# Filling TensorE's waits with products that nothing reads, gathering the first expert round from split rows, and reordering the first FFN tiles

**Trace summary.** How to read it: one execution, slowest core, us unless ns; L and a number is a source line. 1 busy time by engine, 2 the same in 40 slices (tenths; PEclk the granted TensorE clock), 3 DMA queues, 4 the chain that set the end, 5 groups by cost and what they waited for, 6 DMA issues and landing times. The chain is left out here.

```text
span 2210.9 us, 35894 instructions
## 1 busy us (share of the span) xinstructions
PE 2090.8 (95%) x14294; PEld 1909.1 (86%) x14294; DVE 1250.9 (57%) x1844; ACT 933.5 (42%) x1507; POOL 140.8 (6%) x226
## 2 busy tenths in 40 slices
PE   7999898899999998999979899998999999999996
PEld 5777666699999998999967789996899999999994
DVE  1342552633323336566779957645567666766777
ACT  0032440422112214334377746425465665656554
POOL 2001220000000000000012200001100000000012
PEclk9999999999999998999979989998999999999998
DMA  5116674483222311122266632215576786777682
GB/s 155 58 62 209 193 220 143 187 320 99 85 64 77 111 33 56 57 81 76 72 176 195 181 106 67 77 58 171 184 265 223 252 258 234 242 244 260 223 287 107
DMA packets 288982, 340.81 MB, mean 154 GB/s; under 512 B 10727, under 2 KB 243479, under 8 KB 288811
## 3 DMA queue, kind: packets, MB, share of 16 engines
q1 hardware_dynamic: 276262, 293.38, 42.0%
q0 software_dynamic: 12096, 45.16, 5.4%
q10 hardware_dynamic: 504, 0.60, 0.1%
HBM read 292.04 MB, written 47.06 MB: 153 GB/s over the span
## 5 line engine op out<-in xcount | busy, mean ns | idle before, releaser
L1529 PE MATMUL ps<-xgs,blk_hi 128*128 128x384 f32 x1232 | 243.6, 336 | 2.7 <-DVE xgs L2786 2.7
L2391 DVE TENSOR_TENSOR fw_l<-ring,fw_h 128x1024 fp32r<-128x1024 f32 (+1 forms) x60 | 79.9, 1331 | 260.2 <-ACT fw_h L1779 260.2
L1529 PEld LDWEIGHTS ps<-xgs,blk_hi 128*128 128x128 f32 x1232 | 218.4, 189 | 3.6 <-issue 3.0
L1779 ACT ACTIVATE fw_h<-ring 128x1024 fp32r<-128x1024 f32 (+1 forms) x60 | 68.8, 1146 | 322.6 <-PE ps L1218 285.3
L2781 DVE TENSOR_TENSOR blk_lo<-arena,blk_hi 128x2048 fp32r<-128x2048 f32 (+1 forms) x96 | 193.0, 2017 | 12.2 <-ACT blk_hi L2013 12.2
L1531 PEld LDWEIGHTS ps<-xgs,blk_lo 128*128 128x128 f32 x1408 | 182.1, 191 | 0.0
L1531 PE MATMUL ps<-xgs,blk_lo 128*128 128x192 f32 x1408 | 181.9, 271 | 0.0
L2013 ACT ACTIVATE blk_hi<-arena 128x2048 fp32r<-128x2048 f32 (+1 forms) x96 | 162.2, 1699 | 27.5 <-DMA arena<-in_moe_w 27.3
L885 PE MATMUL ps<-xT,ring 128*128 128x288 f32 x640 | 158.9, 412 | 2.8 <-DVEq L2180 1.9
L885 PEld LDWEIGHTS ps<-xT,ring 128*128 128x128 f32 x640 | 123.1, 193 | 37.6 <-DVEq L2180 2.0
L1545 PE MATMUL ps<-blk_hi,hs 128*128 128x512 f32 x528 | 150.1, 392 | 0.0
(11 more groups left out here) (533 smaller groups left out, 4073.7 us busy)
## 6 DMA issues: line engine op xcount, KB each, us to landing
arena<-in_moe_w SPq DMA_DIRECT2D x72, 1024.0 KB, 5.4
ring<-in_moe_w SPq DMA_DIRECT2D x48, 1024.0 KB, 5.3
ring<-in_ssd_w_in SPq DMA_DIRECT2D x48, 512.0 KB, 4.6
ring<-in_ffn_w SPq DMA_DIRECT2D x44, 512.0 KB, 5.2
ring<-in_cache_k SPq DMA_DIRECT2D x64, 256.0 KB, 3.0
arena<-in_cache_v SPq DMA_DIRECT2D x48, 256.0 KB, 3.0
arena<-in_moe_w SPq DMA_DIRECT2D x24, 512.0 KB, 3.8
sorted_x<-ring POOLq DMA_DIRECT2D x1, 10752.0 KB, 33.6
```

Of the source, the lines that this page charges most:

```text
L1529: mmul(o[:, 0:2 * CAP], wh[:, k, :], xgs[:, k, :, :].rearrange("p u n -> p (u n)"), start=(k == 0), stop=False)
L1779: f(fw_h[:, n % RAW, 0:K, :], ring[:, m % RAW, 0:K, (n % 2) * P:(n % 2 + 1) * P], ACT.Copy).then_inc(w_hi, 1)
L2391: tt(fw_l[:, n % RAW, 0:K, :], ring[:, m % RAW, 0:K, (n % 2) * P:(n % 2 + 1) * P], fw_h[:, n % RAW, 0:K, :].bitcast(F32), ALU.subtract).th ...
```

**Starting point.**

| what | value |
|---|---|
| median of 3 runs | 2205.14 us (2204.73 to 2210.22) |
| the profiled execution | 2212.46 us |
| its span, first to last instruction | 2210.9 us |
| busy: PE, PEld, DVE, ACT, POOL | 2090.8, 1909.1, 1250.9, 933.5, 140.8 us |
| mean granted TensorE clock | 0.974 |

**Task.**

```
x = layer_norm(alpha * x + even_mixer(x))   # attention and a gated linear recurrence, one projection in, one out
x = layer_norm(alpha * x + swiglu(x))       # dense FFN, width 2816
x = layer_norm(alpha * x + ssd_mixer(x))    # state-space mixer, chunks of 128
x = layer_norm(alpha * x + moe_swiglu(x))   # router: top 2 of 8 experts, expert width 1408

def moe_swiglu(x, router, w1, w3, w2):
    logits = (x @ router).astype(F32)
    top_v, top_i = lax.top_k(logits, TOP_K)
    gates = jax.nn.softmax(top_v, axis=-1)
    for e in range(N_EXPERTS):
        g_e = jnp.sum(jnp.where(top_i == e, gates, 0.0), axis=-1)
        out = out + g_e[..., None] * swiglu(x, w1[e], w3[e], w2[e])
```

**Patch.** Three things are done.

1. `keep_clock(n, bank)` issues n plain float32 products of `ident` with four copies of itself (512 columns) into a PSUM bank that nothing reads. It stands in seven places: 7 before x arrives, 8 after `layer_norm(0)`, 8 after the step-size bias behind `layer_norm(1)`, 8 after `pre_cb(0)`, 2 after the last state of the mixer's loop, 4 after `layer_norm(2)`, 4 after the last token rows. At the start, `ident` is made first on POOL with a signal of its own, the sample rows of x are loaded first, ACT copies out every second tile of x, and banks are renumbered so that the first projection unit no longer waits for the copies of the parameters.
2. The first round's tokens: ACT copies the rows `xt` into an fp32r high part `xt_h` in two halves of columns, DVE makes the low part (`xt_l`, `xt_l2`), and TensorE multiplies both by `first_hot`, now fp32r, into eight banks (80 records of 192 columns instead of 40 products of two records). ACT copies all eight banks to `xgs`. The space of slots 4 and 5 is used for this, so blocks 4 and 5 of the first round are loaded after these products (SP waits for `xg_tr`). On ACT `blk_round(0, 1)` and `(0, 2)` stand between these copies and the router's exponential behind them; on DVE the gates move behind three `blk_rest`, and the scaling of `xt` by alpha moves from before the rounds into tiles 3 to 5 of the last round.
3. In the FFN's first pair the high-x products of the third block (first of pair `n == 1`) are issued before the low-x products, and its low-x products together with those of the first two blocks.

The diff, cut to its core (index lists of semaphore names and the renumbered parameter copies are left out, indentation is reduced):

```
@@ -300,10 +300,12 @@
+xt_h, xt_l = split_at("xt_h", 0, 5, D), split_at("xt_l", 5 * D, 3, D)
+xt_l2 = nc.alloc_sbuf_tensor_at("xt_l2", [P, 2, D], F32R, offset=ring_base + 4 * 8192)
...
-first_hot = at(18048, 5, CAP)
+first_hot = split_at("first_hot", 18048, 5, CAP)
@@ -357,6 +359,7 @@
+xt_lo, xf_mm = sem("xt_lo"), sem("xf_mm")
@@ -508,9 +511,9 @@
+sp.dma_start(xin[0:NS, NCH, :], I["x_sample"].rearrange("b t d -> (b t) d")).then_inc(in_x, 16)
...
-sp.dma_start(xin[0:NS, NCH, :], I["x_sample"].rearrange("b t d -> (b t) d")).then_inc(in_x, 16)
@@ -658,7 +661,7 @@
-for b in range(NSLOT):
+for b in range(NSLOT - 2):
@@ -671,6 +674,9 @@
+sp.wait_ge(xg_tr, 1)
+for b in range(NSLOT - 2, NSLOT):
+    moe_block(0, 0, b)
@@ -707,7 +713,9 @@
-pool.memset(ident[:], 0.0)
+sel = pool.affine_select
+link(pool.memset(ident[:], 0.0))
+sel(out=ident[:], in_=ident[:], compare_op=ALU.not_equal, fill=1.0, base=0, pattern=[[-1, P]], channel_multiplier=1).then_inc(const_ok, 1)
@@ -724,8 +732,6 @@
-sel = pool.affine_select
-sel(out=ident[:], in_=ident[:], compare_op=ALU.not_equal, fill=1.0, base=0, pattern=[[-1, P]], channel_multiplier=1)
@@ -890,6 +896,12 @@
 def part(c, i=0, k0=0, nk=KD):
...
+def keep_clock(n, bank):
...
+    wide = ident[:].unsqueeze(1).broadcast_to([P, 4, P])
+    for _ in range(n):
+        mmul(ps[:, bank, :].rearrange("p (r c) -> p r c", r=4), ident[:], wide, start=True, stop=True)
@@ -934,27 +946,39 @@
+def x_copied(k):
...
+    if k % 2:
+        pe.wait_ge(act_step.sem, act_step[f"x{k}"])
+    else:
+        pe.wait_ge(x_up, k // 2 + 1)
...
+keep_clock(7, 3)
...
-        pe.wait_ge(x_up, k - 3)
-    b = 2 * (k % 4)
+        x_copied(k - 4)
+    b = 2 * ((k + 2) % 4)
...
-pe.wait_ge(x_up, KD)
+x_copied(4)
+x_copied(5)
...
+x_copied(6)
+x_copied(7)
+pe.wait_ge(const_ok, 2)
@@ -1171,6 +1195,7 @@
 layer_norm(0)
+keep_clock(8, 6)
@@ -1187,7 +1212,13 @@
-for j in range(2):
+pe.wait_ge(w_lo, 2 * RAW + 3)
+for w in (fw_h, fw_l):
+    for k in range(KD):
+        for h in range(2):
+            mmul(ps[:, 4 + h, 0:HALF], w[:, 2, k, :], xf_h[:, k, HALF * h:HALF * (h + 1)],
+                 start=(k == 0 and w is fw_h), stop=False)
+for j in range(3):
@@ -1198,6 +1229,8 @@
 for j in range(2):
     u = 2 * v + j
+    if n == 1 and j == 0:
+        continue
@@ -1226,6 +1259,7 @@
 mmul(ps[:, 7, 0:5 * SH], ones[0:1, :], dt_row[:].rearrange("p c h -> p (c h)"), start=True, stop=False, skip_group_check=True)
+keep_clock(8, 4)
@@ -1399,6 +1434,7 @@
     new_state(t + 1, 1)
+keep_clock(2, 7)
@@ -1458,6 +1494,8 @@
 layer_norm(2)
+pe.wait_ge(xt_up, 6)
+keep_clock(4, 5)
@@ -1494,13 +1532,21 @@
     token_rows(n)
+pe.wait_ge(xt_up, 17)
+keep_clock(4, 7)
...
-for k in range(KD):
-    for c, (m, _) in enumerate(CHUNKS):
-        last = mmul(ps[:, k // 2, (k % 2) * CAP:(k % 2 + 1) * CAP], xt[0:m, c, k * P:(k + 1) * P], first_hot[0:m, c, :],
-                    start=(c == 0), stop=(c == 4))
+for low in range(2):
+    for k in range(KD):
+        if k % 4 == 0:
+            pe.wait_ge(*((xt_lo, k // 4 + 1) if low else (xt_up, 20 + k // 4)))
+        for c, (m, _) in enumerate(CHUNKS):
+            src = xt_h[0:m, c] if not low else xt_l[0:m, c] if c < 3 else xt_l2[0:m, c - 3]
+            last = mmul(ps[:, 4 * low + k // 2, (k % 2) * CAP:(k % 2 + 1) * CAP], src[:, k * P:(k + 1) * P], first_hot[0:m, c, :],
+                        start=(c == 0), stop=(c == 4))
+        if k % 2 and 4 * low + k // 2 < 7:
+            last.then_inc(xf_mm, 1)
@@ -1639,9 +1685,14 @@
-act.wait_ge(const_ok, 1)
+for k in (1, 3, 5, 7):
+    act.wait_ge(x_tr, k + 1)
+    b = 2 * ((k + 2) % 4)
+    f(xT[:, k, 0:SEQ], ps[:, b, :], ACT.Copy)
+    f(xT[:, k, SEQ:T], ps[:, b + 1, 0:NS], ACT.Copy).then_inc(act_step.sem, 1)
+act.sem_inc(free_act1, 2)
+act.wait_ge(const_ok, 2)
...
-act.sem_inc(free_act1, 2)
@@ -2023,13 +2074,29 @@
         blk_round(0, 0)
+act.wait_ge(xt_up, 19)
+for half in range(2):
+    cols = slice(512 * half, 512 * half + 512)
+    f(xt_h[:, 0:4, cols], xt[:, 0:4, cols], ACT.Copy)
+    f(xt_h[0:NS, 4, cols], xt[0:NS, 4, cols], ACT.Copy).then_inc(xt_up, 1)
+blk_round(0, 1)
...
+def first_out(s, low):
+    if 4 * low + s < 7:
+        act.wait_ge(xf_mm, 4 * low + s + 1)
+    else:
+        act.wait_ge(xg_tr, 1)
+    f(xgs[:, 2 * s:2 * s + 2, low, :], ps[:, 4 * low + s, 0:2 * CAP].rearrange("p (k n) -> p k n", k=2), ACT.Copy).then_inc(xs_lo if low else xs_hi, 1)
+for s in range(4):
+    first_out(s, 0)
+blk_round(0, 2)
+for s in range(4):
+    first_out(s, 1)
...
-for b in range(1, 4):
-    blk_round(0, b)
+blk_round(0, 3)
...
-sorted_hi(0)
@@ -2162,22 +2229,23 @@
-for k in range(KD):
+for k in (0, 2, 4, 6):
...
-    b = 2 * (k % 4)
+    b = 2 * ((k + 2) % 4)
...
+dve.sem_inc(free["l1"], 1)
...
-dve.sem_inc(free["l1"], 2)
+dve.sem_inc(free["l1"], 1)
@@ -2756,8 +2824,15 @@
-    i = stt(first_hot[0:m, c, :], slot_of[0:m, 0:CAP], g_w[0:m, 275 + c:276 + c], first_hot[0:m, c, :], ALU.is_equal, ALU.add)
+    i = stt(first_hot[0:m, c, :], slot_of[0:m, 0:CAP], g_w[0:m, 275 + c:276 + c], first_hot[0:m, c, :].bitcast(F32), ALU.is_equal, ALU.add)
...
+dve.wait_ge(blank_out, 32)
+for half in range(2):
+    cols = slice(512 * half, 512 * half + 512)
+    dve.wait_ge(xt_up, 20 + half)
+    tt(xt_l[:, :, cols], xt[:, 0:3, cols], xt_h[:, 0:3, cols].bitcast(F32), ALU.subtract)
+    tt(xt_l2[:, 0, cols], xt[:, 3, cols], xt_h[:, 3, cols].bitcast(F32), ALU.subtract)
+    tt(xt_l2[0:NS, 1, cols], xt[0:NS, 4, cols], xt_h[0:NS, 4, cols].bitcast(F32), ALU.subtract).then_inc(xt_lo, 1)
@@ -2766,11 +2841,6 @@
-dve.wait_ge(act_step.sem, act_step["rt_e"])
-link(tsc(gate[:, 0:5], g_w[:, 260:265], 1.0, None, ALU.add))
-link(dve.reciprocal(gate[:, 0:5], gate[:, 0:5]))
-link(tt(gate[:, 5:10], gate[:, 0:5], g_w[:, 260:265], ALU.mult))
@@ -2786,19 +2856,18 @@
+dve.sem_inc(up_free, 2)
+dve.sem_inc(y_up_d, 1)
...
+dve.wait_ge(act_step.sem, act_step["rt_e"])
+link(tsc(gate[:, 0:5], g_w[:, 260:265], 1.0, None, ALU.add))
+link(dve.reciprocal(gate[:, 0:5], gate[:, 0:5]))
+link(tt(gate[:, 5:10], gate[:, 0:5], g_w[:, 260:265], ALU.mult))
...
-sorted_lo(0)
...
-dve.sem_inc(up_free, 2)
-dve.sem_inc(y_up_d, 1)
...
-for c in range(5):
-    m = CHUNKS[c][0]
-    i = tsc(xt[0:m, c, :], xt[0:m, c, :], ALPHA, None, ALU.mult)
-link(i)
@@ -2861,6 +2930,12 @@
     i.then_inc(dve_step.sem, 1)
+elif v < 6:
+    for c in ((0, 1), (2, 3), (4,))[v - 3]:
+        m = CHUNKS[c][0]
+        i = tsc(xt[0:m, c, :], xt[0:m, c, :], ALPHA, None, ALU.mult)
+    if v == 5:
+        link(i)
```

More of the change, by code:

```diff
@@ L347, in build @@
         dve_step = Steps(sem("dve_step"), ("p_up", "uc_ok", "lam_e", "lam_u", "la_ok", "a2_ok", "lru_end", "dt_a", "dt_u", "dt_ok", "wd_r", "ds_ok", "tk_up", "lt_up", "rt_m", "rt_d", "pos_ok", "hot_ok", "rt_ok", "lh_ok", "yl0", "yl1", "yl2", "yl3"))
-        act_step = Steps(sem("act_step"), ("lam_x", "lam_l", "a_ok", "g_ok", "s_ok", "dt_e", "dt_l", "cs_ok", "ec_ok", "wd_e", "rt_e", "lh_up", "yh0", "yh1", "yh2", "yh3"))
+        act_step = Steps(sem("act_step"), ("x1", "x3", "x5", "x7", "lam_x", "lam_l", "a_ok", "g_ok", "s_ok", "dt_e", "dt_l", "cs_ok", "ec_ok", "wd_e", "rt_e", "lh_up", "yh0", "yh1", "yh2", "yh3"))
         pe_step = Steps(sem("pe_step"), ("p_tr", "dt_mm", "tk_mm", "ds_mm", "lt_mm", "rt_mm", "ct_mm", "lh_mm", "fin0", "fin1", "fin2", "fin3", "fin4"))
@@ L945, in _ @@
                 last.then_inc(x_tr, 1)
-            pe.wait_ge(x_up, KD)
+            x_copied(4)
+            x_copied(5)
             pe.wait_ge(in_par, 16 * 15)
             for n, r in enumerate((P, 112, 32)):
-                last = tr(ps[:, 0, n * P:n * P + r], par_in[0:r, n, :], ident[0:r, 0:r])
+                last = tr(ps[:, 4, n * P:n * P + r], par_in[0:r, n, :], ident[0:r, 0:r])
             for t in range(LT):
-                tr(ps[:, 1, t * DEC_B:(t + 1) * DEC_B], h0_in[0:DEC_B, t * P:(t + 1) * P], ident[0:DEC_B, 0:DEC_B])
-                tr(ps[:, 1, 64 + t * 24:64 + (t + 1) * 24], lhist_in[0:24, t * P:(t + 1) * P], ident[0:24, 0:24])
+                tr(ps[:, 5, t * DEC_B:(t + 1) * DEC_B], h0_in[0:DEC_B, t * P:(t + 1) * P], ident[0:DEC_B, 0:DEC_B])
+                tr(ps[:, 5, 64 + t * 24:64 + (t + 1) * 24], lhist_in[0:24, t * P:(t + 1) * P], ident[0:24, 0:24])
             for t in range(XBC):
-                last = tr(ps[:, 2 + t // 16, (t % 16) * 24:(t % 16 + 1) * 24], shist_in[0:24, t * P:(t + 1) * P], ident[0:24, 0:24])
+                last = tr(ps[:, 6 + t // 16, (t % 16) * 24:(t % 16 + 1) * 24], shist_in[0:24, t * P:(t + 1) * P], ident[0:24, 0:24])
             last.then_inc(pe_step.sem, 1)
+            x_copied(6)
+            x_copied(7)
+            pe.wait_ge(const_ok, 2)
             for n in range(L1_GATES):
@@ L2163, in layer_norm @@
                     tt(y[k], y[k], ln_rstd[n], ALU.mult).then_inc(ln_n, 1)
-            for k in range(KD):
+            for k in (0, 2, 4, 6):
                 dve.wait_ge(x_tr, k + 1)
-                b = 2 * (k % 4)
+                b = 2 * ((k + 2) % 4)
```

(15 more changed lines are left out.)

**After the run.** New time over old: 0.9924, so faster.

The changed kernel takes 2188.93 us (median of four runs, 2184.58 to 2191.13) where the kernel before takes 2205.55 (2204.73 to 2210.22): a ratio of 0.9924, 95% interval 0.9897 to 0.9952, or 16.6 us. The forecast was 2181, with a range from 2164 to 2193. Executions of one kernel lie several us apart, and a profile shows one of them: the profiled execution of before took 2212.46 us and that of the changed kernel 2184.58, so the 27.9 us between these two traces are more than the change is worth.

What follows compares the result with a forecast made beforehand. The prediction took a chain of TensorE work as the bound, shortened where TensorE waits or runs at 1.2 GHz. Terms 6.0 + 5.2 + 2.2 + 0.5 + 0.7 + 8.4 + 1.4 = 24.4 us gave 2181 us, range 2164 to 2193.

Steps and rivals of the forecast that it cites:

- case A: Whole kernel: unread products fit the waits, clock stays up only for dense products next to them; 2172 to 2188 us, chance 0.58.
- C: Whole kernel: no clock gain, only the reorders count, 15.0 us, giving 2190 us; chance 0.22.
- Start: Before the first unit: x earlier 1.7 us, two waits gone 2.8, faster transposes and first products 1.5; 6.0 us.
- First FFN tiles: First FFN pair: full clock, and the third block's high-x products fill the wait for DVE's low tiles; 5.2 us.
- Second LayerNorm: Narrow step-size products and projection behind: clock expected to fall again among the narrow ones; 2.2 us, bounds 0 and 11.1.
- Loop's start: Start of the mixer's loop: DVE and transfers pace most of the slow stretch; 0.5 us, bounds 0 and 5.
- Router: Router's products follow ACT's tiles; faster ones end 0.7 us earlier.
- Split rows and first tile: First expert round: 80 split-row records in 10.3 us bring the first tile 8.4 us earlier; that tile at full clock, 1.4.
- POOL's scatter stays where it is: First round's scatter and the alpha scaling moved to a later round: priced at nothing.
- What is won earlier stays won: Expert rounds: TensorE has no gap after 1580 us, so earlier gains reach the end.
- Rival D: Whole kernel: unread products run at 1.7 us each and overrun their waits; 10 us lost, 2215 us, chance 0.04.
- E: Whole kernel: a later stage, expert weights, was the real pace and takes the gain back; 2203 us, chance 0.04.

Runs made afterwards that it cites:

- e2: The changed kernel without any unread product, the order of x, split rows and FFN order kept: 2205.84 us, ratio 0.9992.
- before again: The kernel before, unedited, profiled a second time: that execution took 2204.0 us; the median of its new runs is 2204.13 us.
- e7: The changed kernel with unread products only at the start, before the step-size products and before the gather: 2186.9 us, ratio 0.9921.
- e5: e3 with the gather's products reordered, four successive k of 128 rows, then those of 64; changes the first round's tokens: 2180.12 us, ratio 0.9882.
- e9: e6 with the gather's products in pairs, 8 of 128 rows, then 2 of 64 rows: 2181.04 us, ratio 0.987.
- e3: The changed kernel with DVE's wait for the scatter moved from before the first expert tile to behind the expert loop: 2185.62 us, ratio 0.9906.
- e6: e3 with one unread product before each of the mixer loop's last two waits and four instead of two behind it: 2183.74 us, ratio 0.9895.
- e8: The kernel before with the unread products alone at the same seven places, without the reorders: 2201.3 us, ratio 0.9981.

**Why the prediction was right, and where it was not.**

Predicted were 24.4 us, measured 16.6; the two traces with equally long mixers show 19.5. The direction and the range were right. The median of 2188.9 lies just outside the 2172 to 2188 of the favoured case A and next to the 2190 of C, so the number alone would have chosen C; `e2` decides against C, and the terms show A's mechanism, the clock kept next to the dense products. The terms, from before again to changed:

**Start**, 6.0 (its upper bound, 14, should have been 15.8 by its own parts): measured 10.1. The transposes were mis-sized. I kept them near the half clock, at 1.5 us gained, from the trace of before; they gave 6.5, of which 4.4 in the transposes of x. They do not raise the clock (10.78 us in `e2`, as in the earlier trace rows), but behind dense products they keep it (6.38 us), through a wait of 1.4 us. This is read from their lengths, as the clock has no record there. The Trainium skill, page "TensorE: Matmul & The Clock Gate", Part 4, that transposes do not engage the full clock, fits `e2`: its first unit begins 4.5 us earlier, the figure worked out by that rule. Behind dense products the measurement decides against it as a price.

**First FFN tiles**, 5.2: measured 5.1. The reorder brings it all; `e2` has 5.1 without a single unread product, and `e7` puts at most 1.0 on the clock.

**Second LayerNorm**, 2.2 with an upper bound of 11.1: measured 3.3, 2.65 in the narrow products and 0.6 behind them. In the changed kernel's second profile it was 1.9. As forecast the clock fell again among them.

**Loop's start**, 0.5: nothing. **Router**, 0.7: measured 0.8, from its first product to the gather.

**Split rows and first tile**, 8.4 + 1.4: measured 5.3 at the first expert tile (20.6 us down to 15.3) and 0.5 behind it. This is the step that failed, in two places. The term "80 records, 10.3 us" took 0.129 us a record from expert products that are all of 128 rows; with every fifth of 64 rows they take 14.5, as `e5` and `e9` show. And "POOL's scatter stays where it is" put at nothing a scatter that takes 32.0 us in the changed kernel instead of 21.1, with DVE's wait for it still in front of the first tile although the alpha scaling had moved away. From the first expert tile to the end the changed kernel takes 624.1 us instead of 619.3: 4.8 of the 5.3 won are given back, and `e3` gets them back. "What is won earlier stays won" held from the third tile on. Of the prediction's own signs, the gather in 10 to 11 us did not come, and a gap in the rounds, named as a sign of being wrong, did.

These terms, with 0.9 us gained between the first unit and the FFN and 1.1 lost between the z products and the router, which no term had and which the changed kernel's second profile does not show, make up the 19.5. That the forecast came so near is partly luck: the start brought 4.1 us more than its term, the first expert round 9.3 less than its two.

Rival C priced the reorders alone at 15 us; `e2` shows 4.8 in its profile, since the split rows at the half clock are slower than the plain ones, and nothing in the medians. That profile is of an execution 6.6 us under `e2`'s median, at a mean clock of 0.975; its eight slower executions show 0.968 to 0.972, and where they lose the rest has no profile. Rival D fell: in the waits that TensorE enters at the full clock an unread product took 0.88 to 0.94 us, and at the start 1.12 to 1.30; only at the loop's end, in the changed kernel's second profile, it took 1.81. E, a later stage giving a gain back, came true for one term, at the scatter instead of at the expert weights.

What stays open: 16.6 us between medians against 19.5 between two traces. Where in the mixer the clock falls in an execution I could only see, not set, and `e6` reached only part of it.

**What to carry to other kernels.**

An unread product has no value of its own: the products alone gave 3 us, the reorders alone nothing, both 16, since they protect the work that follows, and a rewrite that does the same work in narrower pieces must be priced at both clocks. Before counting a step that comes earlier as won, list every semaphore wait that stands in its engines' queues behind it; one that was hidden by lateness is the next bound, and the change may delay what it waits for. And where the same instructions take 3.58 us in one execution and 1.95 in the next, compare stages of several profiles, not two totals.

**What the hardware showed that I had not expected.**

A change of a tile's rows from 128 to 64 and back costs 0.26 to 0.35 us on TensorE in this gather, even where nothing waits. Narrow products of 32 columns, which never brought the clock up in 17.7 us, hold it at 1.00 when a product of 256 columns stands between every twelve records.

The profiled execution of `e8` ran a part of the FFN faster than all the others at the same granted clock of 1.00; its stretch, then the same 2160 records in the changed kernel:

```profile
569.50:859.80 290.30, 289.83 (x2160) 283.50 (x2158) 105.46 (x115) 60.21 (x63) 0.00 (x0) 1.00 0.24 72
```

```profile
557.60:854.30 296.70, 296.22 (x2160) 289.90 (x2158) 105.48 (x115) 60.24 (x63) 0.00 (x0) 1.00 0.24 70
```

Sixteen records begin every 2.08 us there, every 2.13 elsewhere. That fits two executions of `e8` being some 11 us shorter than its ten others at a like mean clock (0.986 to 0.987 against 0.983 to 0.987). What sets it was not tried.
